# Expert blocks of 32 tokens in four column groups, in a fused pooling, convolution and mixture-of-experts block on one core

## The chip, the cores and the metric

The kernel runs on one core of a Trainium2 chip. The metric is the device time of one execution in microseconds (us), the median of several runs. The engines are PE (TensorE, matrix products), DVE (VectorE), ACT (ScalarE), POOL (GpSimd) and SP (SyncE, which here only issues transfers). Everything in the kernel is float32; the large dense products are made of three passes over operands split into a high and a low part.

## What is computed

Cut from the reference, with S = 1024 tokens, D = 1024, 32 experts (4 groups of 8), two experts per token, expert width 512:

```
z = x @ w_in                                    # pooling and convolution mixers on its parts
h = layer_norm(ALPHA * x + mix @ w_out)
group = top1(softmax(h @ w_coarse)); two experts of that group by softmax(h @ w_fine)
for each expert e, for its tokens:
    y_e = (silu(h @ w_gate[e]) * (h @ w_up[e])) @ w_down[e]
y = layer_norm(ALPHA * h + sum of the token's two y_e, weighted)
out = layer_norm(ALPHA * y + (p @ w_ple_proj) * sigmoid(y @ w_ple_gate))
```

Each expert has 6 MB of weights (gate, up and down, 2 MB each), so all 32 are 201 MB. There are 2048 pairs of token and expert. Routed by the reference, the given inputs fill 47 blocks if each expert's rows are padded to whole blocks of 64, and 79 blocks of 32; in the order in which the kernel takes the experts the blocks of 32 are 1 2 1 2 1 6 1 2 2 2 4 2 2 6 1 3 1 3 2 2 2 7 2 3 1 4 1 2 1 4 3 3.

## The kernel before, in words

Five stages follow each other on the core: the input projection with the mixers; the output projection with the first layer norm (`proj_tile`, one tile of 128 tokens after the other), whose result h is stored to `h_dram`; a routing stage on DVE that turns the logits into tables; the expert stage; and the last stage, with the second and third layer norms and the gated layer input (`norm_tile`, `last_tile`, `finish_tile`).

In the expert stage SP loads the weights in pieces of 1 MB, six to an expert, into a ring of four slots, with at most three pieces in flight (`next_expert`, `piece`). A slot's gate and up pieces may be overwritten when that expert's last `gate_up` is done, its down pieces when its last `down` is done. The registers of the loops are the block bounds `bnd`, which routing wrote. For each block of 64 tokens PE does, in this order: `gate_up` (16 matmuls of 128x64 weights against 512 columns, two column groups of the array side by side: rows 0 to 63 of PSUM hold one half of the expert's width, rows 64 to 127 the other), four transposes of the next block's tokens (`h_block`), `down` of the block before (8 matmuls in the same manner), and two transposes of the activated product (`turn_product`). ACT applies silu (`act_silu`), copies the transposed product (`act_at`) and the result (`act_y`) out of PSUM. DVE multiplies gate by up and copies the transposed tokens into `hTb`. POOL gathers the rows of h for each block with an indirect DMA (`gather`) into the single buffer `hblk`, and scatters the block's results with another (`scatter`) to the two places of each token in `y_dram`. At the start of each expert PE's sequencer loads two bounds from memory (`expert`, L1615 and L1616).

In the last stage SP loads each tile's two results from `y_dram` in one plain DMA. The layer norms are each a subtract-and-scale, a product by g and a sum with b, the last two of the third norm on POOL (`scale_shift`).

Waits inside an engine's own chain are also semaphores: every engine runs its instructions in the order in which they stand.

Of the kernel before, what the change touches and what calls it, by code (L numbers as in the profile page):

```python
# [5 lines left out]
P = 128  # L6


def build_block(nc, x, p, w_in, w_pool_mix, pool_scale, w_dw, b_dw, conv_ln_g, conv_ln_b, w_out,
# [7 lines left out]
    _, S, D = x.shape  # L17
# [19 lines left out]
    BT = 64  # L37
# [16 lines left out]
    with ctx:  # L54
        def wd_row(s, k):

            if s < RING_SLOTS:
                return wd_w[s][:, k, :]
            return wd_a[:, k, :] if k < KF - 1 else wd_b[:, :]

        def got(s, m, n):

            return (32 if (s, m) == (RING_SLOTS, 5) else 16) * n


# [10 lines left out]
        gu_w = [at(f"gu_w{s}", [P, KC, 2, FE], f32, RING + s * SLOT) for s in range(RING_SLOTS)]  # L76
# [3 lines left out]
        gu_w.append(at(f"gu_w{RING_SLOTS}", [P, KC, 2, FE], f32, FIX))  # L80
# [25 lines left out]
        io64 = fix("io64", [P, MAXB])  # L106
        iolo = fix("iolo", [P, P])
        if top[0] - CONSTS < D * 4:
            raise ValueError("no room for a row of down")
        tokA = fix("tokA", [P, 2, TT])  # L110
        tokB = fix("tokB", [P, 2, TT])
        halfv = fix("halfv", [P, 1])
# [8 lines left out]
        gtab = fix("gtab", [P, MAXB + 1], i32)  # L121
        stab = fix("stab", [P, MAXB], i32)
        bnd = fix("bnd", [P, NE + 1], i32)
        gidx = fix("gidx", [P, 1], i32)
        sidx = fix("sidx", [P, 1], i32)
        sidx_last = fix("sidx_last", [P, 1], i32)
# [58 lines left out]
        hblk = scratch("hblk", [P, D // 2])  # L185
        hTb = scratch("hTb", [P, KC // 2, 2, BT])
        sg = scratch("sg", [P, FE // 2])
        gact = scratch("gact", [P, FE // 2])
        aT = scratch("aT", [P, KF // 2, 2, BT])
        yb = scratch("yb", [P, D // 2])  # L190
        yb_last = scratch("yb_last", [P, D // 2])
        RSCR = scr[0]

        if RSCR + (KF - 1) * D * 4 > SCR_END:
            raise ValueError("no room for down")
        wd_a = at("wd_a", [P, KF - 1, D], f32, RSCR)
        wd_b = at("wd_b", [P, D], f32, CONSTS)
# [7 lines left out]
        ohab = at("ohab", [P, 2 * TT, 2, MAXB], f32, P2 + 8192)  # L205
        small = [RSCR + 2048 + 1024 + 1024 + 4096]

        def tiny(name, shape, dt=f32):
            size = 4
            for n in shape[1:]:  # L210
                size *= n
            a = at(name, shape, dt, small[0])
            small[0] += (size + 31) // 32 * 32
            return a
# [14 lines left out]
        cmp16 = tiny("cmp16", [P, NE, S // BT])  # L229
# [40 lines left out]
        h_dram = nc.dram_tensor("h_dram", [2 * S, D // 2], f32, kind="Internal").ap()  # L270
        y_dram = nc.dram_tensor("y_dram", [4 * S, D // 2], f32, kind="Internal").ap()
# [19 lines left out]
        rcnt_ready = sem("rcnt_ready")  # L291
# [9 lines left out]
        psc_ready = sem("psc_ready")  # L301
# [37 lines left out]
        y2_own = sem("y2_own")  # L339
# [10 lines left out]
        gath = sem("gath")  # L350
        gidx_ready = sem("gidx_ready")
        sidx_ready = sem("sidx_ready")
# [9 lines left out]
        scat = sem("scat")  # L362
# [71 lines left out]
        def _(sp):  # L434
# [20 lines left out]

            sp.wait_ge(z_done[2], 2 * HEADS)
# [13 lines left out]
            wg_v = w_gate[0].rearrange("(g e) (k q) f -> e g q k f", g=NG, q=P)  # L470
            wu_v = w_up[0].rearrange("(g e) (k q) f -> e g q k f", g=NG, q=P)
            wd_v = w_down[0].rearrange("(g e) (k q) d -> e g q k d", g=NG, q=P)

            def piece(v, s, m, turn=0):

                e, g = NG_TURN * turn + v // NG, v % NG
                def load(dst, src, ks):
                    sp.dma_start(dst, src[bass.ds(e, 1), g, :, ks, :].rearrange("a q k n -> (a q) k n")).then_inc(part_in[s][m], 16)

                if m < 4:  # L480
                    ks = slice(m // 2 * KH, (m // 2 + 1) * KH)
                    load(gu_w[s][:, ks, m % 2, :], (wg_v, wu_v)[m % 2], ks)
                elif s < RING_SLOTS:
                    ks = slice((m - 4) * KF // 2, (m - 3) * KF // 2)
                    load(wd_w[s][:, ks, :], wd_v, ks)
                elif m == 4:
                    load(wd_a[:, 0:KF // 2, :], wd_v, slice(0, KF // 2))
                else:
                    load(wd_a[:, KF // 2:KF - 1, :], wd_v, slice(KF // 2, KF - 1))
                    load(wd_b[:, :].unsqueeze(1), wd_v, slice(KF - 1, KF))  # L490
# [6 lines left out]
            h_rows = h_dram.rearrange("(t q c) n -> t q (c n)", q=P, c=2)  # L497
# [36 lines left out]
            def next_expert(v, turn):  # L534
# [3 lines left out]
                for m in range(6):  # L538
# [5 lines left out]
                    if m >= IN_FLIGHT:  # L544
                        sp.wait_ge(part_in[s][m - IN_FLIGHT], got(s, m - IN_FLIGHT, r + 1))
                    elif s:
                        sp.wait_ge(part_in[s - 1][m + 6 - IN_FLIGHT], got(s - 1, m + 6 - IN_FLIGHT, r + 1))
                    else:
                        sp.wait_ge(part_in[SLOTS - 1][m + 6 - IN_FLIGHT], got(SLOTS - 1, m + 6 - IN_FLIGHT, r))
# [26 lines left out]
            h_tiles = h_dram.rearrange("(t q c) n -> q t (c n)", q=P, c=2)  # L576
            sp.dma_start(xh[:, 0:2, :], h_tiles[:, 0:2, :]).then_inc(h_again[0], 16)
            y_rows = y_dram.rearrange("(t q c) n -> t q (c n)", q=P, c=4)
# [3 lines left out]
            def load_tile(t, b):  # L582
                sp.dma_start(yp[b][:, :, :].rearrange("q c n -> q (c n)"),
                             y_rows[bass.ds(t, 1), :, :].rearrange("a q n -> (a q) n")).then_inc(yp_in[b], 16)
                sp.dma_start(pt[b][:, :], p_rows[bass.ds(t, 1), :, :].rearrange("a q n -> (a q) n")).then_inc(pt_in[b], 16)

            sp.wait_ge(scat, sp_all * 16)
# [4 lines left out]
            sp.wait_ge(gath, sp_all * 16 + 32)  # L592
# [5 lines left out]
            for t in range(2, 4):  # L598

                sp.wait_ge(v2_ready, t - 1)  # L600
                sp.wait_ge(yt_done, t - 1)
                load_tile(t, t % 2)
            for t in range(TT):
                if t + 4 < TT:
                    sp.wait_ge(v2_ready, t + 3)
# [9 lines left out]
        def _(pool):  # L615
# [16 lines left out]
            pool.dma_start(wr[:, :, 0:NG], w_coarse[0].rearrange("(k q) n -> q k n", q=P)).then_inc(small_in, 16)  # L632
            pool.dma_start(wr[:, :, NG:NR], w_fine[0].rearrange("(k q) n -> q k n", q=P)).then_inc(small_in, 16)
# [19 lines left out]
            ramp(io64[:, :], [[1, MAXB]], 0, 0)  # L653
            ramp(iolo[:, :], [[0, 2], [1, BT]], 0, 0)
            ramp(tokA[:, :, :], [[0, 2], [2 * P, TT]], -int(BIG), 2)
            ramp(tokB[:, :, :], [[2, 2], [4 * P, TT]], -int(BIG), 4)
# [4 lines left out]
            own(nc.gpsimd.memset(halfv[0:BT, :], BIG))  # L661
            own(nc.gpsimd.memset(halfv[BT:P, :], BIG + 1.0))
# [9 lines left out]
            def windows(g):  # L672
# [10 lines left out]
                pool.wait_ge(rcnt_ready, NPG)  # L683
# [36 lines left out]
            nc.gpsimd.memset(hblk[:, :], 0.0).then_inc(pool_own, 1)  # L720
            n_own[0] += 1
            pool.wait_ge(pool_own, n_own[0])
# [6 lines left out]
            def gather(n):  # L729
                nc.gpsimd.tensor_copy(gidx[:, :], gtab[:, bass.ds(n, 1)]).then_inc(gidx_ready, 1)  # L730
                pool.wait_ge(gidx_ready, n + 1)
                pool.reg_alu(bound, nil, 2 * S - 1, ADD)
                nc.gpsimd.indirect_dma_start(  # L733
                    out=hblk[:, :], out_offset=None, in_=h_dram,
# [975 lines left out]
```

## Time and profile before

| | us |
|---|---|
| median of 3 runs (1091.89 to 1094.32) | 1093.43 |
| the profiled execution, its own time | 1093.04 |
| its span, first to last instruction | 1090.9 |
| PE busy | 1019.9 (93%) |
| DVE busy | 440.1 (40%) |
| ACT busy | 266.5 (24%) |
| POOL busy | 303.2 (28%) |

The span is the time between the first and the last instruction; 2.1 us of the execution lie around it. A busy share is an average over stages that have different limits, so the stage and its chain of waits have to be read, not the share alone. Line numbers are those of the kernel before.

### The profile page before, as it was taken

Reading aid. Unit: us, or ns where it says so; the run is one execution under the profiler, and the core shown is the slowest. Engines: PE = TensorE matmul, PEld = TensorE weight load, DVE = VectorE, ACT = ScalarE, POOL = GpSimd, SP = SyncE. Lnnn points to the kernel's source line nnn. Section 1 sums busy time; section 2 is a strip of 40 time slices with the busy share of each in tenths; the row PEclk is TensorE's granted clock in tenths of the full one; section 3 lists DMA queues with packets and bytes.
Section 4 is the critical chain, followed back from the end, with each engine's and each line's share of the span. In section 5 each row is a group of like instructions: output and inputs, shape, how many; then the busy total and the mean of one; then the engine's idle time right before and its main releaser. Section 6 shows DMA issues by size and latency. Waiting matters only on the chain.

```text
span 1090.9 us, 13063 instructions
## 1 busy us (share of the span) xinstructions
PE 1019.9 (93%) x4586; PEld 545.3 (50%) x4587; DVE 440.1 (40%) x652; ACT 266.5 (24%) x384; POOL 303.2 (28%) x306
## 2 busy tenths in 40 slices
PE   6999997999988799999999999999999999599893
PEld 4886775578875333333333333333333333388672
DVE  4299999865546110100100100100101005988862
ACT  4236445521101011110110110111111105365541
POOL 3188667400000122122221221221221226023133
PEclk8999998899997999999999999999999999799997
DMA  8211003360079799999999999999999945522200
GB/s 249 59 59 30 10 1 147 123 252 38 38 256 391 268 392 392 398 392 396 394 396 395 394 392 380 391 385 396 391 390 394 344 160 197 221 87 82 82 39 38
DMA packets 116816, 268.36 MB, mean 246 GB/s; under 512 B 8072, under 2 KB 21416, under 8 KB 115760
## 3 DMA queue, kind: packets, MB, share of 16 engines
q1 hardware_dynamic: 108720, 250.63, 61.7%
q0 software_dynamic: 8064, 17.30, 4.4%
q8 instruction: 21, 0.34, 0.1%
q14 instruction: 11, 0.09, 0.0%
HBM read 255.57 MB, written 20.71 MB: 253 GB/s over the span
## 4 chain that ended last, share of the span: by engine, by line
PE 74%; DVE 19%; issue 2%; DMA 2%; ACT 2%; POOLq 0%; POOL 0%; SPq 0%; DVEq 0%; ACTq 0%
PE ps L1588 30%; PE ps L1607 15%; PE ps L394 7%; PE ps L396 7%; PE ps L395 7%; DVE ps L1093 6%; PE ps L1576 3%; DMA wcs<-in_w_in_dram 2%; PE ps L1597 2%; DVE xh L1341 1%; DVE yt L1343 1%; PE ps L1525 1%; DVE wgl L1301 1%; DVE st L1346 1%; DVE diag L1062 1%
## 5 line engine op out<-in xcount | busy, mean ns | idle before, releaser
L1588 PE MATMUL ps<-gu_w,hTb 128*64 128x512 f32 x1504 | 333.1, 595 | 2.8 <-issue 2.0
L1294 DVE TENSOR_TENSOR gact<-sg,ps 128x256 f32<-128x256 f32 x47 | 19.8, 422 | 491.1 <-ACT sg L937 491.1
L1588 PEld LDWEIGHTS ps<-gu_w,hTb 128*64 128x64 f32 x1504 | 104.2, 137 | 198.2 <-issue 197.2
L1607 PE MATMUL ps<-wd_w,aT 128*64 128x512 f32 x576 | 131.5, 599 | 0.0
L1093 DVE SCALAR_TENSOR_TENSOR ps<-uT,prm,ps 128x512 f32<-128x512 f32 x184 | 122.3, 749 | 0.0
L937 ACT ACTIVATE sg<-ps 128x256 f32<-128x256 f32 x47 | 18.0, 383 | 308.6 <-PE ps L1588 308.6
L730 POOL COPY gidx<-gtab 128x1 int32 (+1 forms) x49 | 9.0, 183 | 302.2 <-PE ps L1576 265.3
L748 POOL DMA_INDIRECT y_dram<-yb,sidx x46 | 47.2, 1026 | 127.9 <-ACT yb L949 124.9
L394 PE MATMUL ps<-xTh,wch 128*128 128x512 f32 x192 | 77.8, 405 | 4.3 <-DVE wcl L1031 4.3
L396 PE MATMUL ps<-xTh,wcl 128*128 128x512 f32 x192 | 75.5, 393 | 0.0
L395 PE MATMUL ps<-xTl,wch 128*128 128x512 f32 x192 | 75.5, 393 | 0.0
L1607 PEld LDWEIGHTS ps<-wd_w,aT 128*64 128x64 f32 x576 | 38.0, 136 | 67.8 <-issue 67.8
L949 ACT ACTIVATE yb<-ps 128x512 f32<-128x512 f32 x46 | 27.5, 597 | 177.9 <-PE ps L1607 177.9
L733 POOL DMA_INDIRECT hblk<-h_dram,gidx x49 | 51.8, 1057 | 39.5 <-POOL gidx L730 36.9
L1388 PE MATMUL ps<-ident 128*128 128x512 f32 x116 | 56.1, 638 | 1.5 <-POOL ident L625 1.5
L394 PE MATMUL ps<-wgh,yTh 128*128 128x512 f32 x128 | 51.1, 399 | 2.5 <-ACT sg L976 2.5
L394 PE MATMUL ps<-woh,mh 128*128 128x512 f32 x128 | 53.0, 414 | 0.0
L396 PE MATMUL ps<-woh,ml 128*128 128x512 f32 x128 | 51.3, 401 | 0.0
L395 PE MATMUL ps<-wol,mh 128*128 128x512 f32 x128 | 51.3, 400 | 0.0
L779 POOL TENSOR_TENSOR ob<-ob,g 128x1024 f32<-128x1024 f32 x8 | 19.3, 2410 | 112.9 <-DVE ob L1328 112.9
L396 PE MATMUL ps<-wgh,yTl 128*128 128x512 f32 x128 | 50.1, 392 | 0.0
L395 PE MATMUL ps<-wgl,yTh 128*128 128x512 f32 x128 | 50.1, 392 | 0.0
(232 smaller groups left out, 1350.0 us busy)
## 6 DMA issues: line engine op xcount, KB each, us to landing
gu_w<-in_w_gate_dram SPq DMA_DIRECT2D x64, 1024.0 KB, 8.6
gu_w<-in_w_up_dram SPq DMA_DIRECT2D x64, 1024.0 KB, 8.8
wd_w<-in_w_down_dram SPq DMA_DIRECT2D x48, 1024.0 KB, 8.8
wd_a<-in_w_down_dram SPq DMA_DIRECT2D x8, 1024.0 KB, 8.3
yp<-y_dram SPq DMA_DIRECT2D x8, 1024.0 KB, 5.0
wcs<-in_w_in_dram SPq DMA_DIRECT2D x12, 512.0 KB, 3.9
xh<-in_x_dram SPq DMA_DIRECT2D x4, 1024.0 KB, 10.3
wor<-in_w_out_dram SPq DMA_DIRECT2D x4, 1024.0 KB, 7.9
```

The costliest lines, as they stand in the source:

```text
L394: nc.tensor.matmul(dst, ah, bh, start=first, stop=False)
L395: nc.tensor.matmul(dst, ah, bl, start=False, stop=False)
L396: return nc.tensor.matmul(dst, al, bh, start=False, stop=last)
L733: nc.gpsimd.indirect_dma_start(out=hblk[:, :], out_offset=None, in_=h_dram, in_offset=bass.IndirectOffsetOnAxis(ap=gidx[:, 0:1], axis=0), ...
L748: nc.gpsimd.indirect_dma_start(out=y_dram, out_offset=bass.IndirectOffsetOnAxis(ap=idx[:, 0:1], axis=0), in_=src[:, :], in_offset=None, bo ...
L949: nc.scalar.activation(yb[:, :], bank(3), CP).then_inc(y_ready, 1)
L1093: V.scalar_tensor_tensor(acc, src, prm[:, i, j:j + 1], acc, MUL, ADD).then_inc(conv_step[th], 1)
L1388: T.matmul(bank(b), ident[:, :], ident[:, :].unsqueeze(1).broadcast_to([P, 4, P]), start=True, stop=True)
L1576: ins = T.transpose(bank(1)[:, c * P:(c + 1) * P], hblk[:, c * P:(c + 1) * P], ident[:, :])
L1588: ins = T.matmul(ps[j * BT:(j + 1) * BT, 0, :].rearrange("q (c n) -> q c n", c=2), hTb[:, k % KH, k // KH, :], gu_w[s][:, k, :, j * (FE // ...
L1597: ins = T.transpose(bank(2)[:, c * P:(c + 1) * P], gact[:, c * P:(c + 1) * P], ident[:, :])
L1607: ins = T.matmul(ps[j * BT:(j + 1) * BT, 3, :], aT[:, k % (KF // 2), k // (KF // 2), :], wd_row(s, k)[:, j * (D // 2):(j + 1) * (D // 2)], ...
```

## The change

Blocks hold 32 tokens. `gate_up` makes 32 matmuls to a block, each of 128x32 weights against 256 columns, on four column groups; `down` makes 16. Each group takes a quarter of the width, and in `gate_up` its columns are every second one of a half, so that the product, transposed once, has the rows of `down` in the order in which its weights now lie. The weights of gate, up and down are loaded so that each partition takes one contiguous run of 8 KB; this permutes the index of h, and h is written permuted by the last operation of the first norm. The tokens of a block are gathered in rows of 1 KB into one of two buffers, which POOL copies to `hcur` for PE's transposes. The results are no longer scattered: ACT stores each block of y in block order with four plain DMAs of 32 KB, after the block before has landed, and in the last stage POOL gathers each tile's results with two indirect DMAs. `y_dram` is first filled with x by one DMA in the first stage. Two operations of `scalar_tensor_tensor` take the place of three in the layer norms, in the third norm only for the last tile, where DVE does all of it.

```diff
-    BT = 64
+    BT = 32
+    NQ = P // BT
+    DQ = D // NQ
+    FQ = FE // NQ
...
+            sp.dma_start(y_dram[2 * S:2 * S + S, :], x[0]).then_inc(y_spare, 16)
...
-            wg_v = w_gate[0].rearrange("(g e) (k q) f -> e g q k f", g=NG, q=P)
+            wg_v = w_gate[0].rearrange("(g e) (q h c) f -> e g h q (c f)", g=NG, h=2, q=P)
...
-            wd_v = w_down[0].rearrange("(g e) (k q) d -> e g q k d", g=NG, q=P)
+            wd_v = w_down[0].rearrange("(g e) (h q c) d -> e g h q (c d)", g=NG, h=2, q=P)
...
+            def block_in(n, b, i, first=False):
+
+                pool.wait_ge(gath[b], 16 * (i + 1))
+                if not first:
+                    pool.wait_ge(hbt_done, n)
+                index(n + 2, b)
+                nc.gpsimd.tensor_copy(hcur[:, :], hblk[b][:, :]).then_inc(hc_ready, 1)
+                pool.wait_ge(hc_ready, n + 1)
+                gather(n + 2, b)
...
+            def gather_y(t, b):
+
+                for k in range(2):
+                    pool.reg_alu(bound, nil, MAXB * BT - 1, ADD)
+                    nc.gpsimd.indirect_dma_start(
+                        out=yp[b][:, k, :], out_offset=None, in_=y_dram,
+                        in_offset=bass.IndirectOffsetOnAxis(ap=ypos[:, k * TT + t:k * TT + t + 1], axis=0),
+                        bounds_check=bound, oob_is_err=False).then_inc(yp_in[b], 16)
...
+            def store_y(n, before=None):
+
+                act.wait_ge(y_ready, n)
+                if before is not None:
+                    act.wait_ge(y_stored, before * (16 * NQ))
+                for j in range(NQ):
+                    rows_j = slice(j * BT, (j + 1) * BT)
+                    act.dma_start(y_blocks[bass.ds(n - 1, 1), j, :, :].rearrange("a m n -> (a m) n"),
+                                  yb[rows_j, bass.ds((n - 1) % 2, 1), :].rearrange("q a n -> q (a n)")).then_inc(y_stored, 16)
...
+            with act.Fori(1, act_blocks - 1) as m:
+                act_silu(m + 1)
+                act_y(m + 1)
+                act_at(m + 1)
+                store_y(m + 1, m)
...
-                V.tensor_scalar(vt1[:, :], vt1[:, :], mv1[:, 0:1], sd1[:, 1:2], SUB, MUL).then_inc(ln1_own, 1)
...
-                V.tensor_tensor(vt1[:, :], vt1[:, :], g1[:, :], MUL).then_inc(ln1_own, 1)
...
-                V.tensor_tensor(hb[b][:, :], vt1[:, :], b1[:, :], ADD).then_inc(h_ready, 1)
+                V.scalar_tensor_tensor(hb[b][:, :].rearrange("q (k m) -> q m k", k=KC), by_run(vt1[:, :]), sd1[:, 1:2],
+                                       by_run(b1[:, :]), MUL, ADD).then_inc(h_ready, 1)
...
-                    for j in range(2):
-                        ins = T.matmul(ps[j * BT:(j + 1) * BT, 0, :].rearrange("q (c n) -> q c n", c=2),
-                                       hTb[:, k % KH, k // KH, :], gu_w[s][:, k, :, j * (FE // 2):(j + 1) * (FE // 2)],
+                    for j in range(NQ):
+                        ins = T.matmul(ps[j * BT:(j + 1) * BT, 0, 0:2 * FQ].rearrange("q (a n) -> q a n", a=2),
+                                       hTb[:, k % KQ, k // KQ, :],
+                                       gu_w[s][:, :, k, j // 2 * 2 * FQ:(j // 2 + 1) * 2 * FQ].rearrange("q a (i c) -> q a c i", c=2)[:, :, j % 2, :],
                                        start=(k == 0), stop=(k == KC - 1))
```

## Rows read from the trace of the kernel before

**Rows 1.** The page: 40 slices of the span, PE busy and DMA rate.

```profile
PE   6999997999988799999999999999999999599893
...
GB/s 249 59 59 30 10 1 147 123 252 38 38 256 391 268 392 392 398 392 396 394 396 395 394 392 380 391 385 396 391 390 394 344 160 197 221 87 82 82 39 38
```

**Rows 2.** Chain that ended last, expert stage: start us, us, what.

```profile
386.03 7.02 PE ps L1588 x32
...
397.59 7.02 PE ps L1588 x32
...
439.86 3.58 PE ps L1607 x16
```

**Rows 3.** Stretches, and five's sum: us, busy by engine; clock, DMA share, GB/s.

```profile
700.00:863.00 163.00, 163.00 (x764) 54.84 (x762) 14.31 (x28) 17.57 (x42) 34.81 (x57) 1.00 1.04 390
...
sum 546.50, PE 543.42 PEld 183.11 DVE 48.05 ACT 58.51 POOL 115.81; mean PE 108.68 PEld 36.62 DVE 9.61 ACT 11.70 POOL 23.16
```

**Rows 4.** Groups of instructions, 363.9 to 910.4: busy us, mean ns, idle before.

```profile
L733 POOL DMA_INDIRECT hblk<-h_dram,gidx x48 | 50.7, 1056 | 38.6 <-POOL gidx L730 36.0 <-DMA y_dram<-yb,sidx 1.6 <-issue 1.0
...
L949 ACT ACTIVATE yb<-ps 128x512 f32<-128x512 f32 x46 | 27.5, 597 | 177.9 <-PE ps L1607 177.9
...
L937 ACT ACTIVATE sg<-ps 128x256 f32<-128x256 f32 x47 | 18.0, 383 | 308.6 <-PE ps L1588 308.6
```

**Rows 5.** PE's timeline at a whole-array product and after the first expert.

```profile
374.40 7.09 PE L1588 MATMUL ps<-gu_w,hTb 128*64 128x512 f32 x32 [2.03 <-issue]
...
910.35 20.87 PE L1388 MATMUL ps<-ident 128*128 128x512 f32 x48
```

**Rows 6.** PE's sequencer at line 1627: ns min/median/max, first and last start.

```profile
L1627 PEldq ALU_OP  x15: 36/36/36, 440.2 to 902.5; - x15
```

**Rows 7.** Timeline: contiguous and strided moving operand of 256 columns.

```profile
341.71 0.59 PE L1558 MATMUL ps<-both,behind 128*128 128x256 f32 x2
...
342.14 1.03 PE L1559 MATMUL ps<-both,ones 128*128 128x256 f32 x2
...
342.99 0.61 PE L1388 MATMUL ps<-ident 128*128 128x512 f32 x1
```

**Rows 8.** DMA issues: KB each, median us to landing.

```profile
h_dram<-hb SPq DMA_DIRECT2D x8, 512.0 KB, 2.8
...
hblk<-h_dram,gidx POOLq DMA_INDIRECT x49, 6.2
y_dram<-yb,sidx POOLq DMA_INDIRECT x46, 6.1
```

**Rows 9.** DVE in the routing stage, and the norm's steps: busy us, mean ns.

```profile
L1271 DVE TENSOR_TENSOR ohlo<-iolo,posf 128x1024 f32<-128x1024 f32 x2 | 2.4, 1222 | 0.0
...
L1273 DVE TENSOR_TENSOR ohab<-ohhi,tokA 128x512 f32<-128x512 f32 x2 | 1.4, 693 | 0.1
...
L1257 DVE TENSOR_TENSOR base<-ps,upto 128x256 f32<-128x256 f32 x1 | 0.6, 611 | 0.0
...
L1256 DVE SCALAR_TENSOR_TENSOR upto<-nbf,upto 128x256 f32<-128x256 f32 x1 | 0.4, 426 | 0.0
```

**Rows 10.** Timeline of the turn to the last stage.

```profile
918.44 0.33 SPq L583 DMA_DIRECT2D yp<-y_dram  x1
918.81 0.43 SPq L585 DMA_DIRECT2D pt<-in_p_dram  x1
...
926.39 3.37 DVE L1341 SCALAR_TENSOR_TENSOR xh<-xh,yp 128x1024 f32<-128x1024 f32 x1
```

**Rows 11.** Timeline of the last stage: two tiles' start, the last tile's end.

```profile
1007.40 3.19 DVE L1341 SCALAR_TENSOR_TENSOR xh<-xh,yp 128x1024 f32<-128x1024 f32 x1
...
1025.31 3.42 DVE L1341 SCALAR_TENSOR_TENSOR xh<-xh,yp 128x1024 f32<-128x1024 f32 x1
...
1077.07 0.81 DVE L1328 TENSOR_SCALAR ob<-z,mv,sd 128x1024 f32<-128x1024 f32 x1
...
1080.38 2.34 POOL L781 TENSOR_TENSOR ob<-ob,b 128x1024 f32<-128x1024 f32 x1
```

More of the change, by code:

```diff
@@ L105, in build_block @@
         rbias = fix("rbias", [P, NR])
-        io64 = fix("io64", [P, MAXB])
+        iob = fix("iob", [P, MAXB])
         iolo = fix("iolo", [P, P])
[L108 to L112, printed above, removed]
+        tokq = fix("tokq", [P, TT])
+        quarter = fix("quarter", [P, 1])
         thr = fix("thr", [P, S // BT])
@@ L228, in build_block @@
         incl = tiny("incl", [P, NE])
[L229 removed]
+        cmp16 = at("cmp16", [P, NE, S // BT], f32, scr[0] - 2 * TT * MAXB * 4)
         posf = tiny("posf", [P, 2 * TT])
@@ L590, in _ @@
             sp.dma_start(xh[:, 2:TT, :], h_tiles[:, 2:TT, :]).then_inc(h_again[1], 16)
-            sp.wait_ge(gath, sp_all * 16 + 32)
+            for b in range(2):
+                sp.wait_ge(gath[b], (sp_all >> 1) * 16 + 32)
             sp.wait_ge(wgl_ready, 1)
@@ L719, in _ @@
             pool.wait_ge(op_done, TT)
-            nc.gpsimd.memset(hblk[:, :], 0.0).then_inc(pool_own, 1)
-            n_own[0] += 1
-            pool.wait_ge(pool_own, n_own[0])
+            for b in range(2):
+                own(nc.gpsimd.memset(hblk[b][:, :], 0.0))
             bound = pool.alloc_register("bound")
@@ L756, in _ @@
             pool.wait_ge(h_stored[1], 16 * TT // 2)
-            gather(0)
+            for b in range(2):
+                index(b, b)
+                gather(b, b)
             n_blocks = pool.value_load(bnd[0:1, NE:NE + 1], min_val=NE, max_val=MAXB - 1)
-            for n in range(1, 4):
-                pool.wait_ge(hbt_done, n)
-                gather(n)
-            scatter(0, first=True)
-            with pool.Fori(2, n_blocks) as n:
-                pool.wait_ge(hbt_done, n + 2)
-                gather(n + 2)
-                scatter(n - 1)
-            scatter(n_blocks - 1, last=True)
+            def block_in(n, b, i, first=False):
[6 more added lines that the diff above has]
+                gather(n + 2, b)
+            block_in(0, 0, 0, first=True)
+            block_in(1, 1, 0)
+            with pool.Fori(1, (n_blocks >> 1) + 1) as i:
+                for b in range(2):
+                    block_in(2 * i + b, b, i)
+            pool.wait_ge(y_stored, n_blocks * (16 * NQ))
+            for t in range(2):
+                gather_y(t, t)
             for k in range(1, KP + KC, 2):
@@ L773, in _ @@
                 nc.gpsimd.tensor_tensor(lo, whole, hi.bitcast(f32), SUB).then_inc(wgl_pool_ready, 1)
-            pool.wait_ge(scat, n_blocks * 16)
+            for t in range(2, 4):
+                pool.wait_ge(v2_ready, t - 1)
+                gather_y(t, t % 2)
             pool.wait_ge(ln3_in, 32)
@@ L781, in scale_shift @@
                 nc.gpsimd.tensor_tensor(ob[b][:, :], ob[b][:, :], b3[:, :], ADD).then_inc(o_ready, 1)
-            pairs(pool, scale_shift)
+            for t in range(TT - 1):
+                if t + 4 < TT:
+                    pool.wait_ge(v2_ready, t + 3)
+                    gather_y(t + 4, t % 2)
+                scale_shift(t, t % 2, t)
         @block.scalar
@@ L1572, in h_block @@
             def h_block(n):
-                pe.wait_ge(gath, 16 * n)
-                for c in range(KC // 2):
-                    ins = T.transpose(bank(1)[:, c * P:(c + 1) * P], hblk[:, c * P:(c + 1) * P], ident[:, :])
+                pe.wait_ge(hc_ready, n)
+                for c in range(KQ):
+                    ins = T.transpose(bank(1)[:, c * P:(c + 1) * P], hcur[:, c * P:(c + 1) * P], ident[:, :])
                 ins.then_inc(hbt_done, 1)
@@ L1595, in turn_product @@
                 pe.wait_ge(gact_ready, n + 1)
-                for c in range(KF // 2):
-                    ins = T.transpose(bank(2)[:, c * P:(c + 1) * P], gact[:, c * P:(c + 1) * P], ident[:, :])
+                ins = T.transpose(bank(2)[:, 0:P], gact[:, :], ident[:, :])
                 ins.then_inc(at_done, 1)
```

233 lines of the change are left out of this document (104 added, 129 removed).

## The prediction

> **What bounds the kernel now.** I read the slices of the page first [rows 1]: counted from 0, PE is at 9 tenths in slices 14 to 33, and up to slice 30 the DMA rate is at 380 to 398 GB/s. Half of the span is the expert stage, and PE and the DMA engines are both near their limit there. The next view is the chain that ended last [rows 2]. It never leaves PE in this stage: `gate_up` of one block starts at 386.03 and that of the next at 397.59, so the period is 11.56 us, and 47 blocks of it are 543 us. From 363.9 to 910.4, 546.5 us in all, PE is busy for 543.4 [rows 3]. The DMA engines run at a share of 1.04 until 863, and in the slices after it their rate falls to 160 to 221 GB/s [rows 1, 3]: the weights are ahead of PE, by the four experts with which the ring began. So PE's work per block sets the stage, with the DMA some tens of us behind. Of the bytes, 172 pieces of 1.05 MB (28 experts, and four down pieces) are 180 MB in the 499 us from 364 to 863; at 390 GB/s that stretch moved 195 MB [rows 3], the rest being rows of h and y.
>
> **The change part by part.**
>
> *PE per block.* Now `gate_up` takes 7.02 us and `down` 3.58, which leaves 0.96 us of the period for six transposes, 0.16 each [rows 2]. The 16 calls of `gate_up` at 0.44 us are half-width; the whole-width call of 512 columns costs 20.87 / 24 = 0.87 us (two records to a call) [rows 5]. So two column groups run fully side by side. No row has four groups. If they too overlap fully, 32 calls with half the columns cost half: (7.02 - 0.17) / 2 + 0.17 = 3.6 us, where 0.17 is the drain, and `down` 1.88. Three transposes remain, 0.48 us. That is 6.0 us a block. The lower bound is the same; the upper bound is two at a time, 11.1 us. I take 6.0, as the overlap of two is complete.
>
> *The sequencer.* At the first expert's end, where no `down` lies between, PE waited 2.03 us for "issue" [rows 5]: the two bounds and the branches. Later this is covered. The loop's bookkeeping starts at 440.2, 0.34 us into the `down` of 439.86 [rows 2, 6], so the sequencer is about 16 instruction pairs ahead of the array. After the change 16 pairs are half of `down` and one transpose, 1.1 us, and 0.9 us of the 2.0 is bare at each of 31 expert changes (bounds 0 and 2.0): 28 us. Inside an expert the bookkeeping is short and stays hidden. PE's chain: 79 x 6.0 + 28 = 502, plus the last `down` and the start, 505 us.
>
> *The moving operand's stride.* `gate_up` now reads every second float. The nearest rows are two products of 256 columns: contiguous 0.43 us for its two records, with one float out of 32 it is 0.85 (341.71, 342.14, 342.99) [rows 7]. So a stride can double the time; at a step of 32 floats. Bounds: nothing, or 3.4 us a block. I take nothing, since a step of 2 is nearer to 1 than to 32, and keep the other end as a rival.
> The Trainium skill (SBUF — State Buffer, the note on cachelines under Door 1) says that reads hold full rate if at least two fall into each line of 16 bytes. By that rule, the trace agrees: one float per line ran at half the rate, and step 2 leaves two, so the sum by it stays as mine; by the strided row it would be 270 us more.
>
> *ACT and the stores of y.* ACT's own work per block shrinks: silu 0.38 and the copies 0.60 and 0.38 [rows 4] lose half their columns. But ACT gets four DMA issues per block, each 0.37 to 0.47 us apart (918.44, 918.81) [rows 10], and before them a wait: the four stores of the block before must have landed. What is queued behind is the next block's silu, and PE's `turn_product` waits for that. This closes a loop: three issue pitches (1.3 us), the time L from the last issue to its landing, and 0.4 us of waking: 1.7 + L per block. L is not in the trace for ACT's queue. The nearest rows: 2.8 us for a store of h on SP's queue, mostly with little else moving; 6.1 us for a scatter of y beside the full weight stream [rows 8]. The stores are plain as the first and loaded as the second: I take 4.7, between them, so 6.4 us a block, 506 us in all. It binds inside an expert (6.4 against 6.0), PE's chain at expert changes (6.9). Part of that adds up: I take 520 us for the stage instead of 546.5, so -26.
> The Trainium skill (DMA: Bandwidth & Descriptors, Anatomy of one DMA) has about 2.0 us plus the bytes over 436 GB/s for a DMA. By it L is 2.1 us, the loop is 3.8 us and hidden, and the stage is PE's 505; the trace's 6.1 us beside the weight stream speaks against it.
>
> *The weight stream.* The same 180 MB; with 8 MB for gathered rows and 79 x 0.13 = 10 MB for stores, 199 MB. At 390 GB/s 511 us, so the last piece lands near 875, and the last expert's three blocks end some 13 us later, 888: within 4 us of my 884. The longer runs can only shorten that. So the DMA is a second floor, not the bound.
>
> *POOL and the gathers.* POOL's block: an index, a copy to `hcur` (at most a quarter of the 2.34 us of its product of 1024 columns [rows 11], 0.6 us), an issue of 1.06 us [rows 4], under 3 us of 6 with the gaps. Two buffers give each gather two periods, 12 us, against 6.2 us to landing [rows 8]. Hidden; with one buffer it wouldn't be.
>
> *Before the stage.* The routing tables: MAXB goes from 64 to 96, thresholds from 16 to 32. The compare and its sum go from 0.69 to 1.22 each [rows 9], +1.1; the one-hot tables lose a product of 0.69 per half and grow two by half, -0.1; one table fewer, -0.3. The first token block waits for a second gather issue and the copy, +0.8. The last tile's norm is one pass shorter, -0.5. Sum +1. The fill of `y_dram` falls into slices 4 and 5, where the rate is 10 and 1 GB/s [rows 1]; if it ran into the loads of w_out it would cost up to 20 us.
>
> *After the stage.* Before, DVE's first norm starts at 926.39, 16.0 us after the last `down` at 910.35 [rows 5, 10], behind a scatter and a load in series and DVE's own splitting of weights. After: stores of 2 to 3 us, then two gathers of 6 [rows 8]: about the same, with POOL's splitting later by the four gathers; I take +1 (from -3 to +6). Tiles follow at 17.9 us (1007.40 to 1025.31) [rows 11], a chain of DVE and ACT. The norm loses one pass and hides the root, -1.05; the first sum now reads h with a stride: the strided 256 columns cost 611 ns against 426 [rows 9], 0.74 us per 1024. Net -0.3 x 6 = -2. The last tile: 0.81, twice 2.34 and gaps (1077.07 to 1080.38 + 2.34 = 1082.72) [rows 11] become two DVE passes of 1.28: -3. Sum -4.
>
> **The sum.** +1 - 26 - 4 = -29 us on the profiled execution's 1093.04: 1064. That execution is 0.4 us off the median of 1093.43, so the median's prediction is 1064 too.
>
> **The rivals.**
> - *Both loops hide.* L under 4 and the boundary mostly covered: the stage is 79 x 6.0 = 474 plus little, held up by the DMA at about 485 to 490: -58, 1033 to 1045. For it: the weight rate may rise with longer runs. Against: the 2.03 us of issue.
> - *The store loop takes over (the other side).* With L = 6.1, as the scatter shows, a block takes 7.8 us, 79 of them 616 us: +70, near 1160. It decides from 1.7 + L = 6.95, L = 5.25 us. For it: the same engines carry 1.04 of their share. Against: a plain store on a queue of its own has no descriptors to be made by POOL.
> - *The stride bites.* +3.4 x 79 = 270 us, near 1330.
> - *Four groups overlap less than fully.* At two at a time 11.1 us a block, near 1460; at three quarters of my rate the matmuls take 7.1 instead of 5.3 us, +1.8 x 79 = 142, near 1200; it decides at +0.37 us a block. The Trainium skill (TensorE: Matmul & The Clock Gate, Part 3) has three column tiles at 2.38 times one; by such a ratio gate and down would be some 1.3 us longer per block, 1160 by an estimate from it; the full overlap of two in the trace speaks against it.
> - *No change.* Gains and losses cancel, say L = 5.2.
>
> **How the numbers follow.** Forecast (1045 to 1085, its own range) 0.43; both loops hide 0.24; store loop 0.16; stride 0.07; groups 0.07; no change 0.03. Faster is the first two and, rounded, 0.68; same 0.03; slower 0.29. "Same" is within 0.2%, about what a measurement of this kernel can tell from no change. The low end 1035 leaves out 0.04 of the second case; the high end 1150 leaves out stride, most of groups and the worst of the store loop, 0.16.
>
> **What would show it.** In the profile after: `gate_up` of one block about 3.6 us in the chain and its records of 256 columns at a pitch that fits four at a time (stride and groups); PE's idle time before L1588 by "issue", about 0.9 us at expert changes; the landing time of y's stores, and ACT's idle time before them put down to DMA (store loop: over 5.2 us and PE idle behind silu); PE's waits for weights near zero until the end; the DMA rate in the stage (above 395 means longer runs pay); the tile period near 17.6. The prediction is wrong if the stage's period is set by anything of which no row of before gives the price, the first being the four groups and L.

## The result and the profile after

The changed kernel takes 1205.0 us (median of four runs, 1202.6 to 1206.5) against 1093.5 for the kernel before: a ratio of 1.102, 95% interval 1.0997 to 1.1043. Its profiled execution has a span of 1200.5 us against 1090.9. By the first and the last product of the expert stage (the first is a transpose of h), 1.9 of the 109.6 us lie before the stage, 110.3 in it (364.4 to 1022.6, 658.2 us, against 362.5 to 910.4, 547.9), and behind it 2.6 are saved (177.9 against 180.5). The forecast was 1064.

First one row of the page of the kernel before: the packets with which instructions were fetched (packets, MB, share of the DMA engines).

```profile
q8 instruction: 21, 0.34, 0.1%
```

Then the page of the changed kernel, where [rows 1] had a flat stage:

```profile
PE   6999997999887869858869868779859899759996
PEclk8999998899989979979979879979979999969998
GB/s 243 37 53 176 1 1 233 213 62 35 295 318 315 417 410 217 414 403 263 405 283 145 412 353 351 391 198 102 385 366 219 415 318 54 297 115 62 114 36 53
q10 hardware_dynamic: 15168, 10.37, 2.9%
q8 instruction: 81, 1.33, 0.4%
```

Both engines that were at their limit now have holes. The rate reaches 410 to 417 GB/s (before 380 to 398), but it falls to 54, 102, 145, 198 in other slices; PE is at 5 to 9 tenths. A stream with holes isn't the bound, and neither is an engine with holes: each waits for something. The groups of the stage say whether it is the products:

```profile
L1600 PE MATMUL ps<-gu_w,hTb 128*32 128x256 f32 x5056 | 334.6, 417 | 98.8 <-issue 94.4
L1619 PE MATMUL ps<-wd_w,aT 128*32 128x256 f32 x2528 | 152.8, 382 | 0.6 <-ACT aT L932 0.6
L939 ACT ACTIVATE yb<-ps 128x256 f32 (+1 forms) x78 | 29.9, 383 | 104.7 <-PE ps L1619 104.6
L928 ACT ACTIVATE sg<-ps 128x128 f32<-128x128 f32 x79 | 21.9, 277 | 470.3 <-PE ps L1600 275.7
```

The waits of PE from 365 to 1021 us (us in total, times, the longest):

```profile
PE ps L1600 <- issue: 94.4, 32, 9.4
PE ps L1609 <- DVE gact L1301: 27.1, 22, 3.7
```

94 us are PE's own sequencer, once per expert; 27 are waits for `gact`, which comes behind ACT's silu. The chain that ended last, for 40 us of the stage (start, duration, what):

```profile
591.62 6.13 DMA y_dram<-yb
...
601.12 0.33 PE ps L1609
601.44 7.85 issue
609.30 1.08 PE ps L1600 x7
610.37 2.62 issue
612.99 4.97 PE ps L1600 x57
...
622.73 7.35 DMA y_dram<-yb
...
640.05 3.78 PE ps L1600 x59
643.83 0.37 PE ps L1588 x2
644.20 1.86 PE ps L1619 x32
646.06 0.26 PE ps L1609
```

Read it from the last rows up. Where nothing hinders it (640 to 646), a block is 3.78 + 0.37 + 1.86 + 0.26 = 6.27 us: the 6.0 of the forecast, nearly. Above it stand two waits of 6.1 and 7.4 us for the stores of a block to land, and one of 7.85 us for issue. Within the 7.85 the sequencer's records hold one branch of 5.95 us, the jump back of PE's loop over four experts (L1645), and 1.8 us of reading two bounds. Such slow branches come 13 times in the stage and make 49.1 us: six jumps back of 5.95 to 7.24, four of 1.2 to 2.9 at L1637, where the blocks behind the first are skipped, and three under 0.5. In the kernel before no branch of the stage took over 0.4 us. The jump back over four experts, in the kernel before and in the changed one (ns min/median/max, first and last start):

```profile
L1634 PEldq COMPARE_BRANCH  x7: 83/214/237, 417.6 to 833.5; - x7
```

```profile
L1645 PEldq COMPARE_BRANCH  x7: 77/6141/7242, 420.2 to 952.6; - x7
```

A stall costs more than its length. The rows of four stretches behind that jump (busy times, granted clock, DMA share, GB/s):

```profile
600.00:609.00 9.00, 0.33 (x1) 0.14 (x1) 0.62 (x2) 0.90 (x3) 0.26 (x1) 0.63 1.01 411
609.00:613.00 4.00, 1.09 (x9) 0.24 (x10) 0.00 (x0) 0.00 (x0) 0.00 (x0) 0.50 1.03 417
613.00:617.00 4.00, 4.00 (x48) 2.36 (x51) 0.00 (x0) 0.00 (x0) 0.00 (x0) 0.62 0.46 191
617.00:622.00 5.00, 5.00 (x81) 2.53 (x77) 0.62 (x2) 0.83 (x3) 1.54 (x3) 1.00 0.12 21
```

PE stood nearly idle from 600 to 609; then the granted clock is 0.50, the 1.2 GHz level, and the 57 products behind take 4.97 us where 60 take 3.78. Over the whole stage the clock is 0.91, before it was 1.00. In the last of these rows the stream is at 21 GB/s: PE gives the slots of the ring back late, and SP has nothing to issue. Over the stage SP waits 126.1 us for a `gate_up` and 45.1 us for a `down` to free a slot.

What the landing of a y store hangs on shows in ACT's queue in the same stretch (four issues, then the next block's silu):

```profile
630.23 1.86 ACTq L948 DMA_DIRECT2D y_dram<-yb  x4
632.43 0.28 ACT L928 ACTIVATE sg<-ps 128x128 f32<-128x128 f32 x1 [5.21 <-DMA y_dram<-yb]
632.94 0.38 ACT L939 ACTIVATE yb<-ps 128x256 f32 x1 [0.23 <-PE ps L1619]
633.45 0.28 ACT L932 ACTIVATE aT<-ps 128x128 f32<-128x128 f32 x1
633.67 1.86 ACTq L948 DMA_DIRECT2D y_dram<-yb  x4
```

The issues at 630.23 had waited for the block before, and held the silu up by 5.21 us. Those at 633.67, in the hole of the stream, had nothing to wait for. Over all blocks, from the start of the last of the four issues to the last packet of the store queue, the trace gives a median of 6.1 us where weights move and 1.1 us where they don't.

### The profile page after: what moved, and what is told of

The parts are those of the page before. It is cut to its first block, busy times and chain, and to the rows that moved or that the text cites. A ratio compares the mean times of both kernels' runs of the same rounds, so it can differ in the third digit from the quotient of the medians.

```text
span 1200.5 us, 25401 instructions
## 1 busy us (share of the span) xinstructions
PE 1008.3 (84%) x9867; PEld 643.1 (54%) x9868; DVE 437.5 (36%) x698; ACT 274.6 (23%) x480; POOL 326.4 (27%) x374
## 4 chain that ended last, share of the span: by engine, by line
PE 41%; DMA 24%; DVE 16%; issue 10%; ACTq 7%; ACT 2%; POOL 0%; SPq 0%; DVEq 0%; POOLq 0%
DMA y_dram<-yb 21%; PE ps L1600 12%; PE ps L383 7%; PE ps L384 6%; PE ps L385 6%; ACTq L948 6%; DVE ps L1100 5%; PE ps L1619 5%; DVE yt L1356 2%; DMA wcs<-in_w_in_dram 1%; PE ps L1538 1%; DVE yt L1359 1%; PE ps L1588 1%; DMA yp<-y_dram,ypos 1%; DVE diag L1069 1%
## 5 line engine op out<-in xcount | busy, mean ns | idle before, releaser
L1600 PE MATMUL ps<-gu_w,hTb 128*32 128x256 f32 x5056 | 334.6, 417 | 98.8 <-issue 94.4
L1600 PEld LDWEIGHTS ps<-gu_w,hTb 128*32 128x32 f32 x5056 | 179.6, 115 | 226.4 <-issue 128.4
L1301 DVE TENSOR_TENSOR gact<-sg,ps 128x128 f32<-128x128 f32 x79 | 22.7, 287 | 604.2 <-ACT sg L928 589.1
L1619 PE MATMUL ps<-wd_w,aT 128*32 128x256 f32 x2528 | 152.8, 382 | 0.6 <-ACT aT L932 0.6
L928 ACT ACTIVATE sg<-ps 128x128 f32<-128x128 f32 x79 | 21.9, 277 | 470.3 <-PE ps L1600 275.7
L1619 PEld LDWEIGHTS ps<-wd_w,aT 128*32 128x32 f32 x2528 | 74.1, 109 | 54.5 <-issue 13.1
L713 POOL DMA_INDIRECT hblk<-h_dram,gidx x82 | 83.8, 1022 | 71.2 <-POOL hcur L741 68.7
L939 ACT ACTIVATE yb<-ps 128x256 f32 (+1 forms) x78 | 29.9, 383 | 104.7 <-PE ps L1619 104.6
L681 POOL TENSOR_TENSOR acc<-acc,prod 128x1024 f32<-128x1024 f32 x20 | 47.8, 2390 | 7.2 <-ACT prod L844 5.5
L1609 PE MATMUL ps<-ident,gact 128*128 128x128 f32 x79 | 26.1, 330 | 27.3 <-DVE gact L1301 27.1
```

What stands on the lines that cost most here:

```text
L681: nc.gpsimd.tensor_tensor(acc2[:, :], acc2[:, :], prod[n % 3][:, :], ADD).then_inc(prod_used, 1)
L713: nc.gpsimd.indirect_dma_start(out=hblk[b][:, :], out_offset=None, in_=h_dram, in_offset=bass.IndirectOffsetOnAxis(ap=gidx[b][:, 0:1], axi ...
L939: nc.scalar.activation(yb[:, bass.ds((n - 1) % 2, 1), :].rearrange("q a n -> q (a n)"), bank(3)[:, 0:DQ], CP).then_inc(y_ready, 1)
L1600: ins = T.matmul(ps[j * BT:(j + 1) * BT, 0, 0:2 * FQ].rearrange("q (a n) -> q a n", a=2), hTb[:, k % KQ, k // KQ, :], gu_w[s][:, :, k, j / ...
L1609: ins = T.transpose(bank(2)[:, 0:P], gact[:, :], ident[:, :])
L1619: ins = T.matmul(ps[j * BT:(j + 1) * BT, 3, 0:DQ], aT[:, k, :], wd_w[s][:, k, j * DQ:(j + 1) * DQ], start=(k == 0), stop=(k == KF - 1))
```

## The experiments

Theories at the start. S: the store loop of ACT sets the pace. J: PE's sequencer, which must fetch its code again at jumps, does. W: the weight stream does. Ratios are to the kernel before, run beside each.

**Stores waited for two blocks later.** Two buffers with a semaphore each; ACT waits for the buffer it is about to fill. (ACT's loop takes two blocks a round.)

```
-                if before is not None:
-                    act.wait_ge(y_stored, before * (16 * NQ))
...
+            with act.Fori(1, half - 1) as i:
+                act_block(2 * i + 2, 1, (y_stored[1], i * (16 * NQ) + 1))
+                act_block(2 * i + 3, 0, (y_stored[0], (i + 1) * (16 * NQ)))
```

> The changed kernel, with one semaphore and one buffer for every second block: the stores of a block are waited for two blocks later instead of one. Theory S (the store loop sets the pace of the expert stage: 1.9 us of issues plus a landing of 6 to 7.5 us is 8 to 9 us per block against 6.3 us of TensorE): the loop falls to half, 4.7 us, and hides; what is left is TensorE's 79 x 6.27 = 495 us, 31 register sections of about 1.8 us (56) and the slow jumps (47 by the branches at L1645 and L1637), 600 to 610 us of stage instead of 655, so 1150 to 1160 us. Theory J (TensorE's own jumps are the main cost, and the store waits lie beside them): 1190 or more. Theory W (the weight stream starves TensorE): no change, 1205.

Measured: 1148.4 us, ratio 1.0507 (1.0479 to 1.0535), the stage 606.6 us. ACT has no wait for a landing left. S holds, and W falls: the weights are moved as before, and 57 us go. The slow branches take 57.3 us here, where they took 49.1.

**No jump back on PE.** The loop over groups of four experts is written out.

```
-            with pe.Fori(0, (NE - 1) // SLOTS) as r:
+            for r in range((NE - 1) // SLOTS):
```

> The changed kernel, with the loop over groups of four experts on TensorE written out, so that no jump leads back over four experts' code. The six branches that took 6 to 7 us (38 us in all) go. Theory J: those 38 us, and some us of the slower products behind each, come off: 1150 to 1165. Theory S: the store loop still needs 8 to 9 us per block, and only what it did not cover of the jumps comes off: 1180 to 1200. If straight code is fetched no faster than a jump's target, the stalls come back in other places: 1205 or more.

Measured: 1156.2 us, ratio 1.0622 (1.0551 to 1.0692), the stage 609.9 us. The slow branches go from 49.1 to 6.4 us, and all of that shows in the time, 48.8 us less: the reading by which the store loop would cover most of it was wrong. What remains is mostly the store loop: of the chain of the stage the landings are 54.5% and ACT's issues 14.4%, and in its first 100 us there is little else:

```profile
402.87 6.38 DMA y_dram<-yb
410.94 6.59 DMA y_dram<-yb
420.12 5.92 DMA y_dram<-yb
427.75 6.16 DMA y_dram<-yb
435.60 6.44 DMA y_dram<-yb
```

The starts are 7.6 to 9.2 us apart here (1.9 of issues and the landing). Over the whole stage the blocks are 7.65 us apart on average, because in the holes of the stream, where the stores land early, the pitch falls to PE's 6.27; the median is 8.1.

**Both.**

> Both edits together. Theories S and J together leave TensorE's chain alone, 495 us of blocks, 56 of register sections, about 10 of forward jumps: a stage of 560, 1105 to 1115 us. Theory S alone: as with the stores alone, 1150 to 1160. If the two edits' gains overlap fully, no better than the better of them.

Measured: 1079.0 us, ratio 0.9862 (0.9807 to 0.9917): 1.4% below the kernel before. The stage is 533.6 us. The two edits give 57 and 49 us alone, 126 together. Some of the 20 us between goes with the clock: PE's busy time in the stage falls by 6.5 us with each alone (531.5 to 525.0 both times) and by 22 with both (509.3), at a granted clock of 0.91, 0.92, 0.96 and 0.98. Another 4 are slow branches: 57.3 to 10.2 us where the stores don't hinder, 49.1 to 6.4 where they do. How the rest divides is open. 1105 had been expected because every boundary was counted at 1.8 us; PE waits for issue at 12 of them, 20.7 us in all.

**Short packets again.** The weights' places in SBUF are interleaved as in the kernel before, which splits the transfers into packets of 2 KB (gate, up) and 4 KB (down); the products read the same rows.

```
-                    dst = gu_w[s][:, m % 2, m // 2 * KH:(m // 2 + 1) * KH, :].rearrange("q k f -> q (k f)")
+                    dst = gu_w[s][:, m // 2 * KH:(m // 2 + 1) * KH, m % 2, :]
```

> The changed kernel, with the weights' places in SBUF interleaved so that a gate or up piece moves in packets of 2 KB and a down piece in packets of 4 KB, as in the kernel before; their rows, the order of h and the products stay those of the change. Theory P (each small packet of a y store waits in its engine's queue behind a weight packet, which is 8 KB and takes 0.34 us after the change: 8 data packets and 4 semaphore writes per engine and block, 12 x 0.34 = 4 us of the landing): with packets of a quarter the landing falls to about 3.5 us, the store loop to 5.5 us, and the time to that with the stores two ahead, 1150 to 1165. Theory Q (the landing is long because the engines are fully loaded, whatever the packets' size): landing stays 6 to 7.5 us, 1200 to 1210. If 2 KB packets lower the rate (before 390 GB/s against 415), the stage still isn't bound by it.

**Two weight pieces in flight instead of three.**

```
-    IN_FLIGHT = 3
+    IN_FLIGHT = 2
```

> The changed kernel with two weight pieces in flight instead of three. Theory P (a store's packets take turns with single weight packets in each engine): the landing stays at 5.7 to 6.9 us and the time at 1205, or it grows by what the stream loses. Theory B (the store waits behind the weight bytes already handed to the engines, 3 MB, 7.5 us at 410 GB/s): with 2 MB the landing falls to about 5 us and the time to 1160 to 1180.

Measured: 1163.2 us (1.0653, 1.0617 to 1.0689) and 1150.8 us (1.0532, 1.0507 to 1.0558). First two waits of the chain with short packets, then two with two pieces in flight:

```profile
449.49 4.52 DMA y_dram<-yb
455.70 4.59 DMA y_dram<-yb
```

```profile
378.84 5.44 DMA y_dram<-yb
386.50 5.67 DMA y_dram<-yb
```

The median to the last packet, beside the stream, is 4.9 us with short packets and 4.7 with two pieces, against 6.1. So the size of the weight packets (84 ns each at 2 KB, 309 ns at 8 KB) lengthens the landing, and so does a third piece in flight; neither theory P nor B has it alone. Whether the third piece does it by standing ahead of the stores or by filling gaps of the engines isn't separated: with two pieces the stream beside such stores runs at a share of 0.92 to 0.96 (329 to 363 GB/s), in the changed kernel at 1.01 to 1.02 (403 to 418). The changed kernel's own longer runs made its stores slower: short packets give back 42 us of its 111, although the slow branches take 60.8 us with them against 49.1. Of the 54 us of the two pieces, 6 are slow branches (43.2 us). The Trainium skill (DMA: Bandwidth & Descriptors, Queues, rings and completion order) has each DMA engine go round its queues and drain a whole packet, of some 9 to 17 descriptors, before it switches. That less stands ahead of a store when the weight packets of the profile are shorter agrees with that; the effect of one piece less in flight goes beyond it.

**The boundary made lean** (on top of both edits). The lower bound is the register of the expert before, and the upper is read behind the first `gate_up`.

```
-                lo = 0 if s_before is None else pe.value_load(bnd[0:1, bass.ds(v, 1)], min_val=0, max_val=MAXB)
-                hi = pe.value_load(bnd[0:1, bass.ds(v + 1, 1)], min_val=1, max_val=MAXB)
...
                 gate_up(lo, s, r)
+                hi = pe.value_load(bnd[0:1, v + 1:v + 2], min_val=1, max_val=MAXB)
```

> The version with both edits, and at each expert's start one bound less to read: the lower one is the register that the expert before left, and the upper one is read behind the first block's gate_up instead of ahead of it. If the 20.7 us that TensorE still waits for issue at 12 of the expert changes are the register section of 1.8 us running bare, 0.4 to 0.6 us of it stays at the boundary and the wait falls to 5 us: 1079 - 15 = 1064 (1058 to 1070). If the waits are the fetch of instructions and not their work, nothing changes: 1079. If the weight stream (409 GB/s through most of the stage) is the floor by now, at most 5 us come off, and the time reappears as TensorE waiting on pieces.

Measured: 1065.6 us, ratio 0.9729 (0.9703 to 0.9755), the stage 520.6 us. PE's waits for issue before `gate_up` fall to 11.9 us at 7 places; the slow forward branches take 10.6 us. Now the stream is near its limit again (clock, share, GB/s last), and up to about 680 us the chain runs through the weight pieces, though PE is busy for 297 of the 303 us:

```profile
377.00:680.00 303.00, 297.36 (x4668) 153.97 (x4659) 29.36 (x94) 39.02 (x141) 72.42 (x141) 1.00 1.02 411
680.00:850.00 170.00, 162.13 (x2499) 83.54 (x2495) 15.57 (x50) 20.76 (x75) 38.51 (x75) 0.98 1.01 407
```

**Both edits, short packets.** The edit is that of the short packets.

> The version with both edits, with the weights in packets of 2 and 4 KB again. The store loop is covered there, so a shorter landing is worth nothing; what is left of the packet size is the stream's rate, 409 GB/s in this version's stage against 390 in the kernel before. If the stage is bound by TensorE alone: 1079, no change. If the stream is a floor close by: 199 MB at 390 instead of 409 GB/s is 510 instead of 487 us, and the ring, started four experts ahead, is drained sooner: up to +15 us, 1085 to 1095.

Measured: 1082.8 us, ratio 0.9891 (0.9869 to 0.9912), not told apart from the 1079.0 with long runs. With the store loop loosened and PE's chain in front, the size of the packets makes no difference that can be told. What the longer runs do give is rate; the same stretch with long runs and with short packets (clock, share, GB/s last):

```profile
377.00:834.00 457.00, 436.80 (x6720) 231.11 (x6716) 42.33 (x136) 56.39 (x204) 104.70 (x204) 0.98 1.01 409
```

```profile
377.00:834.00 457.00, 433.13 (x6640) 227.36 (x6636) 41.73 (x134) 55.56 (x201) 103.18 (x201) 0.98 1.04 392
```

**The kernel before with eight experts in PE's loop.**

```
-            with pe.Fori(0, (NE - 1) // SLOTS) as r:
+            with pe.Fori(0, (NE - 1) // (2 * SLOTS)) as r2:
+                for u in range(2):
+                    r = 2 * r2 + u
...
```

> The kernel before, with eight experts instead of four in the body of TensorE's loop (three rounds instead of seven, seven experts behind it); nothing else differs, and the products are those of before. In the kernel before no jump takes over 0.4 us; four experts of it are some 860 loads and products in the program, four of the changed kernel 1580, eight of before 1730. Theory C (code that is larger than what the sequencer keeps is fetched again at a jump back): the two or three jumps back take 6 to 7 us each, partly covered by the work already queued: 1093 + 10 to 20, 1103 to 1113. Theory G (the slow jumps belong to the four groups' mass of short products, not to the size of the loop): 1093.

Measured: 1108.1 us, ratio 1.0131 (1.0108 to 1.0153). There are two jumps back, and each of the two branches took over 6 us (6.24 and 6.10); instruction packets go from 21 to 47, 16 KB each. The first of them in the chain:

```profile
488.58 0.37 PE ps L1597 x2
488.94 4.99 issue
493.94 6.24 PE ps L1588 x15
```

Theory C holds: the size of the loop's body does it, in a kernel without any column group of 32. The body is 950 instructions in the kernel before, about 1650 in the changed one and 1900 here (counted from the kernels: two weight loads and two products to each call, and the transposes and the registers' work). The limit lies between 950 and 1650. Fetching by itself isn't the stall: the version without a jump back fetches 66 instruction packets, where the changed kernel has 81, and its slow branches are down to 6.4 us.

The Trainium skill (Runtime: NRT & Kernel Launch, Instruction fetch mechanics) has code come in blocks of 16 KB, 256 instructions, and a taken branch wait for a fetch if its target isn't in the two blocks held. That the large bodies wait agrees; by it the body of 950 would wait as well, and it didn't. The same section gives PE room for 2048 instructions, by which both large bodies would fit, and they didn't. The measured jumps decide.

**The kernel before with two parts of the change**, 8 KB runs with h permuted and the shorter norms.

```
+            wg_v = w_gate[0].rearrange("(g e) (q h c) f -> e g h q (c f)", g=NG, h=2, q=P)
...
+                                       gu_w[s][:, :, k, j * (FE // 2):(j + 1) * (FE // 2)].rearrange("q a (i c) -> q a c i", c=2),
```

> The kernel before (blocks of 64 tokens in two column groups, y scattered) with two parts of the change alone: weights in runs of 8 KB with h permuted, and the two layer norms in two operations. The stage is bound by TensorE there, so the longer runs give nothing in it; the norms give 1 to 4 us around it: 1089 to 1093. If the longer packets delay the gathers and the scatter of y (6 us to landing, which had a period of 11.6) by more than the slack, slower: 1095 to 1110.

**The same without the step**: w_down's rows in the old order, so that gate and up are read contiguously (the edit against the version just above).

```
-            wd_v = w_down[0].rearrange("(g e) (h q c) d -> e g h q (c d)", g=NG, h=2, q=P)
+            wd_v = w_down[0].rearrange("(g e) (k q) d -> e g q k d", g=NG, q=P)
```

> The kernel before with gate and up in runs of 8 KB, h permuted, the norms in two operations, and w_down's rows in their old order (packets of 4 KB), so that the gate_up product reads each half's 256 columns without a step. The same with the stepped order took 1106, with gate_up at 7.34 us instead of 7.02. If the pattern of the moving operand is all of that (0.32 us x 47 blocks = 15 us): gate_up back at 7.02 us and 1089 to 1093. If the longer packets slow something else: over 1097.

Measured: 1106.4 us (1.0107, 1.0088 to 1.0125), and 1091.0 us without the step (0.9973, 0.9961 to 0.9985). One row of the chain of each:

```profile
494.99 7.34 PE ps L1587 x32
```

```profile
502.23 7.02 PE ps L1590 x32
```

The stepped operand costs 0.32 us per block, 15 us over the stage (563.1 against 547.9); the expectation of the first run hadn't foreseen it. Without it, the longer runs and the norms give 3.0 us against the 1094.0 beside it; in the profiled executions the stage is the same 547.9, and 2.6 us are saved behind it (177.9 against 180.5).

**The fastest version without the step**: w_down's rows in the old order in the version with the lean boundary.

```
-                                       gu_w[s][:, :, k, j // 2 * 2 * FQ:(j // 2 + 1) * 2 * FQ].rearrange("q a (i c) -> q a c i", c=2)[:, :, j % 2, :],
+                                       gu_w[s][:, :, k, j * FQ:(j + 1) * FQ],
```

> The version with both edits and the lean boundary, with w_down's rows in their old order, so that a column group takes 128 neighbouring columns of gate and up and the moving operand has no step; the down pieces then move in packets of 4 KB, gate and up in 8 KB. In the changed kernel's stage gate_up takes 3.78 us for 64 records and down 1.86 for 32, which is 57 against 53 ns per record after 0.17 us of drain. Theory T (the step of two floats costs those 4 ns): gate_up falls to 3.55 us, 18 us of TensorE's work over 79 blocks; as the weight stream is the chain up to 680 us by now, only a third to all of it shows, 1048 to 1060. Theory R (the 4 ns are the two separate runs of 128 columns, which remain): gate_up stays at 3.78 us, 1065.

```profile
705.54 3.59 PE ps L1609 x64
709.50 1.86 PE ps L1628 x32
```

Theory T holds for the product: 3.59 us instead of 3.78 in every block that nothing hinders. The time, 1061.9 us, ratio 0.9731 (0.9705 to 0.9758), isn't told apart from 1065.6; 1048 to 1060 was expected. PE's stage work fell by 12 us (492.3 busy against 504.7), but the stage by 3 (517.4): PE now waits 6.7 us for pieces of up, and up to 680 us the chain goes through the stream.

## Why the prediction was wrong

**PE per block was right.** 6.0 was forecast, 6.27 measured. Four column groups overlap fully: without the step 3.59 us, the forecast's 3.6. `down` took 1.86 (1.88 forecast). The rival of the partial overlap falls, and with it the ratio of the Trainium skill (TensorE: Matmul & The Clock Gate, Part 3), 2.38 for three groups. Of the difference 0.19 is the step, and 0.15 the transposes (0.63 us, 0.48 forecast). "I take nothing" for the stride was too little, if far from the other end: 12 us of PE's busy time in the stage (504.7 against 492.3 without the step), where the trace before had only 32 floats as a neighbour. The rule of the Trainium skill (SBUF — State Buffer, the note on cachelines under Door 1), full rate with two floats to a line, is off by 5% here (3.78 us against 3.59).

**ACT and the stores of y is the step that failed, by its term L.** I took 4.7 us, between 2.8 for a store with little else moving and 6.1 for a scatter beside the stream [rows 8]. It is 6.1 to the last packet, and mostly 6 to 8 us to ACT's waking; with nothing else moving it is 1.1. The issues were short as well: 0.51 us apart in the chain, where 0.37 to 0.47 had been read. With the waits moved two blocks back 57 us go. The row measured under load was the right neighbour, and the argument against it (a plain store needs no descriptors from POOL) didn't touch what made it long. Nor was the change itself held against L: its packets of 8 KB lengthen what waits beside them. The rival "the store loop takes over" had 0.16, 7.8 us a block, a stage of 616 us and 1160 in all. The kernel in which mostly that loop is left has 7.65, 609.9 and 1156. That its average fits so well is in part luck: beside the stream a block takes about 8.1 us, and the blocks in the stream's holes, of which the rival knew nothing, 6.27. By the Trainium skill (DMA: Bandwidth & Descriptors, Anatomy of one DMA), whose figure is for transfers that GpSimd issues, L was 2.1 us; these stores are ACT's, with 1.1 us to the last packet when the stream is away and about three times the figure beside it.

**The sequencer was priced in part, and this is the second step that failed.** 0.9 us at each of 31 boundaries, 28 us, was too much where the code runs straight and the stores don't hinder: 20.7, slow forward branches included. What no term held is that a body of 1650 instructions is fetched again at its jump back, and PE stands for 6 to 7 us: with the jumps written out, 42.7 us of slow branches and 48.8 us of time go. This takes the case from the rival's 1160, by itself just past the range, to 1205. A row of before that could have raised it was the 21 instruction packets on its page, beside a change that made PE's code 1.7 times as long.

**The weight stream** was rightly a second floor. The forecast had it at 511 us by 390 GB/s; at the measured 411 the same 199 MB are 484 us, and the two fastest versions have stages of 521 and 517 us with the chain in the stream up to about 680 us, more than half of it. With PE busy for 504 and 492 us of them, both engines are near their limit there, and "both loops hide" (1033 to 1045) isn't reached.

**POOL and the gathers** stay hidden: PE waits for `hcur` once, 1.9 us. **Before the stage** the first `gate_up` starts 1.4 us later, +1 forecast. **After the stage** it is -2.6 us, -4 forecast: DVE's first norm starts 21.6 us behind the last product instead of 16.0, at the bad end of the forecast's range, and from there to the end it is 8.1 us shorter (156.4 against 164.5); the first sum of the norm takes 2.02 us with the stride where it took 1.22, as forecast; and the last tile takes 2.65 us instead of 5.65:

```profile
1194.78 1.28 DVE L1336 SCALAR_TENSOR_TENSOR ob<-z,mv,g 128x1024 f32<-128x1024 f32 x1
1196.15 1.28 DVE L1340 SCALAR_TENSOR_TENSOR ob<-ob,sd,b 128x1024 f32<-128x1024 f32 x1
```

The change holds a gain of 2.7%, behind two waits that it brought along: with these and the boundary mended it runs at 1062 to 1066 us. That a forecast of 1064 stood here is chance; its terms were others.

## What to carry to other kernels

A wait for a store's landing inside a loop is priced by the landing under the load that the loop runs in, never by an idle one, and a change that makes the neighbours' packets longer raises it; wait two buffers back instead. A change that multiplies an engine's instructions is checked against its loops: the body that fitted may be fetched again at every round, and an engine that stood for 6 us runs slower for some us more. And a reading order that costs nothing in waits can still cost in every product: compare the same product's time with and without the step.

## What was not expected of the hardware

- A jump back over 1650 or 1900 instructions on PE takes 6 to 7 us beside a full weight stream, 4.6 to 6.6 with two pieces in flight; over 950 instructions, under 0.4.
- A moving f32 operand with a step of two floats: 3.78 instead of 3.59 us for 64 records of 256 columns, 7.34 instead of 7.02 for 32 of 512. In the second the runs also fall from 256 to 128 columns; in the first only the step differs.
- The last packet of four 32 KB stores comes 1.1 us behind the last issue with the stream away, 6.1 us beside three 1 MB transfers in 8 KB packets, 4.9 beside three in 2 and 4 KB packets, 4.7 beside two in 8 KB packets.
